# Three PSUM banks for the transposes and one for the weighted values in the prompt attention of an NSA layer

### Which function is being tuned?

```python
def gqa_attend(q, k, v, qpos, kpos, mask, slopes):
    s = jnp.einsum('...qgrd,...kgd->...grqk', q, k).astype(jnp.float32) * NSA_SCALE
    dist = (qpos[..., :, None] - kpos[..., None, :]).astype(jnp.float32)
    s = s - slopes[:, :, None, None] * dist[..., None, None, :, :]
    p = masked_softmax(s, mask[..., None, None, :, :])
    o = jnp.einsum('...grqk,...kgd->...qgrd', p.astype(v.dtype), v)
    return o, p
...
    o_cmp, p_cmp = gqa_attend(q, kcb, vcb, pos, cpos, cpos[None, :] <= pos[:, None], slopes)
...
        o_sel = lax.map(sel_chunk, (qc, ic, pc)).swapaxes(0, 1).reshape(B, T, G, R, d)
...
        o_win, _ = gqa_attend(q, kw, vw, slopes)   # by blocks of queries: window_prompt
...
    o = gate[:, :, 0] * o_cmp + gate[:, :, 1] * o_sel + gate[:, :, 2] * o_win
```

### Which lines change?

The ring of the transposes gets a third bank: banks 4, 5 and 6. The weighted values keep bank 7 alone, for all rounds. Since round r now writes the bank of round r-1, TensorE waits, before the weighted values of round r, for the finish of round r-1 (semaphore `ml` at r) instead of that of round r-2. VectorE's finish reads bank 7. Instructions are the same in number and shape.

```diff
-        ring = Ring(order, 2, 4)
+        ring = Ring(order, 3, 4)
...
                 def weighted(r):
                     sms = rounds[r][3]
-                    if r >= 2:
-                        pe.wait_ge(S["ml"], r - 1)
+                    if r >= 1:
+                        pe.wait_ge(S["ml"], r)
...
-                                t = nc.tensor.matmul(bank[half:half + HD, 6 + r % 2, k * VW:(k + 1) * VW], pT[:, slot, at:at + HD], va[:, b0 + b, br, g, :], start=b == 0, stop=b == nb - 1)
+                                t = nc.tensor.matmul(bank[half:half + HD, 7, k * VW:(k + 1) * VW], pT[:, slot, at:at + HD], va[:, b0 + b, br, g, :], start=b == 0, stop=b == nb - 1)
...
                 def finish(r):
...
-                    o4 = bank[:, 6 + r % 2, 0:n * VW].rearrange("p (k x) -> p k x", x=VW)
+                    o4 = bank[:, 7, 0:n * VW].rearrange("p (k x) -> p k x", x=VW)
```

### Where does the old version spend its time?

The page is one execution under the profiler, slowest core; times in us unless marked ns, Lnnn a source line. Parts: engine busy times, 40 slices in busy tenths (PEclk is TensorE's granted clock), DMA queues, the critical chain, the costliest instruction groups (busy, mean ns, idle before and its releaser), DMA issues. The chain is left out here.

```text
span 3014.1 us, 68121 instructions
## 1 busy us (share of the span) xinstructions
PE 2620.2 (87%) x25366; PEld 1730.6 (57%) x25366; DVE 1160.8 (39%) x3114; ACT 798.0 (26%) x1654; POOL 162.3 (5%) x313
## 2 busy tenths in 40 slices
PE   6999888889996559799999799989999997888878
PEld 4556455666664434345546688866666664555434
DVE  2111355545454932101100000037666674666533
ACT  1111344433332110001100000026565553444300
POOL 0000000011110100000000000000000002122100
PEclk9999899999998679899998799999999997999889
DMA  4000200177775241241106477740000004776632
GB/s 179 23 15 13 69 1 1 33 219 230 219 221 94 27 150 54 99 168 40 46 30 171 130 229 225 227 122 9 2 2 2 2 2 142 218 222 214 223 113 75
DMA packets 313012, 321.10 MB, mean 107 GB/s; under 512 B 72571, under 2 KB 290091, under 8 KB 312364
## 3 DMA queue, kind: packets, MB, share of 16 engines
q1 hardware_dynamic: 225964, 233.15, 25.2%
q10 hardware_dynamic: 86720, 83.60, 9.1%
HBM read 289.59 MB, written 30.27 MB: 106 GB/s over the span
## 5 line engine op out<-in xcount | busy, mean ns | idle before, releaser
L2198 PE MATMUL bank<-cm_room 64*64 64x114 f32 (+1 forms) x4608 | 296.9, 441 | 6.2 <-DMA cm_room<-cache_nsa_kv 6.2
L2198 PEld LDWEIGHTS bank<-cm_room 64*64 64x64 f32 x4608 | 254.1, 163 | 45.9 <-DMA cm_room<-cache_nsa_kv 7.0
L2023 PE MATMUL bank<-cm_room 128*128 128x512 f32 (+3 forms) x576 | 225.0, 551 | 0.0
L314 PE MATMUL bank<-ev_hT,ev_w 128*128 128x384 f32 (+1 forms) x576 | 173.4, 460 | 6.1 <-ACT zaT L257 6.1
L2023 PEld LDWEIGHTS bank<-cm_room 128*128 128x128 f32 (+1 forms) x576 | 103.9, 182 | 117.3 <-issue 106.4
L2469 PEld LDWEIGHTS bank<-np_va,np_pT 128*64 128x64 f32 x4224 | 131.7, 138 | 64.3 <-issue 61.8
L954 PE MATMUL bank<-ident,ms_pg 128*128 128x128 f32 x1024 | 134.4, 285 | 35.8 <-DMA ms_pg<-cache_mla 27.4
L2446 PE MATMUL bank<-kT,np_q 64*128 64x512 f32 (+3 forms) x768 | 148.8, 506 | 9.5 <-DMA np_q<-qT_scratch 8.6
L954 PEld LDWEIGHTS bank<-ident,ms_pg 128*128 128x128 f32 x1024 | 117.2, 146 | 50.5 <-DMA ms_pg<-cache_mla 30.7
L314 PEld LDWEIGHTS bank<-ev_hT,ev_w 128*128 128x128 f32 x576 | 108.3, 190 | 64.3 <-ACT zaT L257 6.5
L2469 PE MATMUL bank<-np_va,np_pT 128*64 128x65 f32 x4224 | 145.0, 225 | 0.0
(11 more groups left out here) (523 smaller groups left out, 4022.4 us busy)
## 6 DMA issues: line engine op xcount, KB each, us to landing
ms_pg<-cache_mla SPq DMA_DIRECT2D x388, 144.0 KB, 2.8
ns_pg<-cache_nsa_kv SPq DMA_DIRECT2D x320, 128.0 KB, 3.0
cm_room<-cache_nsa_kv ACTq DMA_DIRECT2D x262, 128.0 KB, 3.8
cm_room<-cache_nsa_kv SPq DMA_DIRECT2D x250, 128.0 KB, 4.3
ns_pg<-cache_nsa_kv ACTq DMA_DIRECT2D x192, 128.0 KB, 3.4
ms_pg<-cache_mla ACTq DMA_DIRECT2D x124, 144.0 KB, 3.2
ev_w<-w_in_even SPq DMA_DIRECT2D x8, 768.0 KB, 10.3
cm_room<-w_in_odd SPq DMA_DIRECT2D x24, 256.0 KB, 6.3
```

What stands on the lines that cost most here:

```text
L314: t = nc.tensor.matmul(bank[:, f, :widths[x3]], w[:, k, col:col + P], hT[:, x3 % 2, k, :widths[x3]], start=k == 0, stop=k == KD - 1)
L2023: t = nc.tensor.matmul(bank[:n, f, 0:hi - lo], hT[:, i // 3 % 2, k, at:at + n], wt[:, k, lo:hi], start=k == 0, stop=k == KD - 1)
L2198: t = nc.tensor.matmul(out(blk)[kind * HD:(kind + 1) * HD], phi[blk * BLK:(blk + 1) * BLK, kind, x, :], rows(kind, blk, x), start=x == 0, ...
```

### What were the times without the change?

| what | us |
|---|---|
| time, median of three runs | 3008.97 (3007.55 to 3012.21) |
| the profiled execution's own time | 3015.96 |
| its span in the profile | 3014.1 |
| TensorE (PE) matmul, busy in the span | 2620.2 (87%) |
| VectorE (DVE) busy | 1160.8 (39%) |
| ScalarE (ACT) busy | 798.0 (26%) |
| GpSimd (POOL) busy | 162.3 (5%) |

### Faster or slower?

The kernel now needs 1.2% less time.

The changed kernel takes 2974.03 us (median of four runs, 2972.26 to 2976.23); the kernel before took 3010.59 us in the same comparison (four runs, 3007.55 to 3016.82). The ratio is 0.9876, with a 95% interval of 0.9859 to 0.9894: faster by 36.6 us, or 1.2%. The profiled execution after took 2976.23 us, its span is 2974.4 us.

The account below looks back on a forecast made before the run. TensorE's in-order program was taken to bound the prompt rounds. From 3009 us, 34.6 us removed and 2 to 4 us given back, about 32 us saved, gave 2977 us, range 2968 to 2993.

Parts of the forecast that it names:

- The step behind it: In the prompt rounds, about 500 of 3009 us, TensorE's in-order program is the bound, its matmuls busy 92.48 of 100 us.
- 34.6 us removed: In the transposes, 80 waits of a round's third chunk for ScalarE's copy of the first, 34.6 us together, saved.
- The reason given for the waits: In the transposes, ScalarE can copy out the first chunk only once it is complete and, often, after an exponent.
- Nearly all of this should go: With three banks the third chunk takes a bank long copied out, so nearly all the 34.6 us of waits should go.
- 2 to 4 us given back to exponents, bias and finish: In the rounds, 2 to 4 us lost again to TensorE's waits on exponents, bias and the previous round's finish.
- The way to the other side: VectorE's finish comes late behind the bias; 96 rounds each wait 0.70 us, 67 us in all, ending at 3041; slower: 0.04.
- the sum of 32 us: Over the rounds, 34.6 us removed and 2 to 4 us given back: about 32 us saved.

### Why was the prediction right, and which terms were off?

The main cause of the 36.6 us is that the third chunk of transposes in a round no longer waits for ScalarE to copy out the first. With the change made in full but the old wait put back (three banks, each fill still waiting for the chunk two places back), the kernel took 3012.54 us, 0.9995 times the time of the kernel before, against 2974.03 us without the wait.

- The forecast of 2977 us, with a range of 2968 to 2993, held. The step behind it, that TensorE's in-order program bounds these rounds and that its 80 waits go, is what the trace shows: 80 waits of 34.6 us became 15 of 4.7 us, and the rounds fell from 492.5 to 450.2 us, first to last product with the values. TensorE's matmuls now fill 98% of them.

- The term "34.6 us removed", the idle time of the 80 waits, was too small. The rounds gave 42 us: 27.8 idle and 14.2 busy, at the same granted clock. A gap also ends a run of matmuls and begins another, and the records of the separate matmuls overlap less: six transposes in a row take 0.82 us, two and four apart 0.38 + 0.63 us. One round measured from start to start was 0.53 us shorter without its wait, 0.34 of it idle. That is the usual round: 63 of the 80 waits were of 0.34 us, the other 17 longer, up to 1.40 us. From each round's first transpose to the next round's, the 62 rounds with a wait of 0.34 us that have a next one gave 33.6 us, 0.54 each; the 17 with a longer wait gave 9.8 us, less than the 13.1 us of their waits; and the 16 without one lost 1.1. With the old wait in half of the rounds alone, that half took 246 us and the same half without it 225, and 7.3 of the 21 us were busy time. The Trainium skill (TensorE: Matmul & The Clock Gate, Step-by-step: what each phase is for) says that the drain of one matmul overlaps the fill of the next, and that an isolated one can't hide it; the 0.19 us between 0.38 + 0.63 us and 0.82 us agrees with that, as far as the ends of the records, which are modelled, can show it.

- The reason given for the waits, that ScalarE can copy only when the first chunk is complete "and, often, after an exponent", fits the long ones: in the trace before, the copy of the first chunk stood right behind an exponent in 24 of the 80 rounds, and all 17 waits above 0.34 us are among these.

- "Nearly all of this should go" was almost so. What stays are 15 waits in rounds with four chunks, of which there are 24: the fourth takes the first one's bank and can come before its copy is done. In one such round of the kernel after, TensorE's timeline has the wait after twelve transposes, not after eight:

```profile
2258.42 1.53 PE L2455 MATMUL bank<-ident,np_ps 128*128 128x128 f32 x12
2260.42 0.41 PE L2455 MATMUL bank<-ident,np_ps 128*128 128x128 f32 x2 [0.47 <-ACT np_pT L2542]
```

- "2 to 4 us given back to exponents, bias and finish" missed in the rounds. Weight loads waited for the finish for 4.1 us in 6 places instead of 1.5 us in 2, but the matmuls behind them were idle for 0.1 us in all. The scores' matmuls waited for the bias for 0.6 us, once, where before they did not. The waits of the transposes' weight loads for exponents did not get longer, as forecast, but shorter: 10.7 and 6.7 us became 3.2 and 1.5. With three banks and the old wait put back they were 9.7 and 7.5, so they hang on that wait; that ScalarE gets its chunks earlier and so also comes to the next exponent earlier fits this, but no run tested it.

- The way to the other side, that VectorE's finish comes late and each of the 96 rounds waits out its 0.70 us, did not come about. In all rounds the finish of the round before ended ahead of the weighted values, by 0.35 us at the least. With the values in one bank and the ring at two, the kernel took 3013.91 us, 0.9992 times the time before (0.9974 to 1.0011).

- That the sum of 32 us came so close to the measured 36.6 is in part luck. The rounds gave 10 us more than the sum. The measured difference of whole launches carries their scatter: its interval is 32 to 42 us, and against 19 later runs of the kernel before (median 3013.59 us) it is 39.6 us. The code ahead of the rounds is the same in all these kernels, and yet the first product with the values started between 2011.9 and 2023.4 us in the five profiled executions. A difference of a few us between single launches can't be read as a gain or loss of the rounds; their own length can, which was 492.5, 492.5 and 492.2 us in the three kernels with the old wait in all rounds.

### What carries over to other kernels?

When an engine with an in-order program is nearly full, count its waits and price a usual one from start to start of the same piece of work in two places, with and without the wait; the idle time in the profile leaves out the restart, which was a third of the price here (14.2 of 42 us). Buffers should go where the bottleneck waits, not where there are already two by habit: the values' second bank could go for nothing because their finish ended ahead of its next use in every round, while the transposes' third bank freed 42 us. To part a buffer from the wait that it removes, keep the buffer and put the wait back.

### What did the runs show of the hardware?

A run of 128x128 float32 transposes has a price for its start and a smaller one for each further transpose: 8 in a row took 1.09 us and 12 took 1.53 us, 0.11 us for each one more, while each single record lasts 0.27 us and a run of four takes 0.63 us. So in a run the next transpose starts 0.11 us after the last one, and the other 0.16 us of its record are covered by those behind it; before a gap they are not, which is about the 0.19 us of the restart. The ends of these records are modelled, so the split between idle and busy is less certain than the 0.53 us by which one round without its wait is shorter, which rests on starts alone.
